# Recurrence of a hybrid block: scores and value products as three rounded matmul passes in place of fp32 ones

## The edit

Scores and value products are issued as three passes over rounded operands. Queries and keys are split into a head and a rest by GpSimd, one head of the recurrence at a time. The values are rounded by ScalarE as it evacuates them, and VectorE subtracts to get their rest. The decays are written straight into a packed buffer of probabilities; after the last probability of a head ScalarE rounds the buffer in three chunks and VectorE subtracts in three chunks, and TensorE's value products wait for all three. The value rows are 258 wide (two columns of ones). ScalarE's squares of row tile t move behind the absolute values of the denominators of tile t + 1.

```diff
@@ -30,7 +30,10 @@
 CW = S + TAPS - 1
-VW = HD + 1
+VW = HD + 2
+PROB_AT = {(0, 0): 0, (1, 0): 512, (0, 1): 640, (1, 1): 1024, (0, 2): 1280, (1, 2): 1536, (0, 3): 1920, (1, 3): 2048}
+PROB = 2560
+CHUNKS = ((0, 1024), (1024, 1536), (1536, PROB))
 COL_U, COL_ZA, COL_QK, COL_V, COL_O, COL_ZB, COL_GATES, COL_GA, COL_GB = (
...
@@ -169,13 +172,21 @@
         qkT = at("qkT", [P, 2 * KT, S], R1)
-        vrow = at("vrow", [P, TT, HEADS * VW], R3)
         ogT = at("ogT", [P, KT, S], R0)
-        decay = at("decay", [P, 4, S], OP)
-        prob = at("prob", [P, 2, TT, S], OP + 8 * K)
-        hrow = at("hrow", [P, TT, HD], OP + 24 * K)
-        hfwd = at("hfwd", [P, 2, HD], OP + 28 * K)
-        hsq = at("hsq", [P, HD], OP + 30 * K)
+        v_hi = at("v_hi", [P, TT, HEADS * VW], R3, F32R)
+        v_lo = [at(f"v_lo{h}", [P, TT, HD], place, F32R)
+                for h, place in enumerate((R0 + 4 * K, R0 + 8 * K, R0 + 12 * K, OP + 28 * K))]
+        qk_lo = at("qk_lo", [P, 2 * KT, S], R1, F32R)
+        places = [(OP + 20 * K, OP + 24 * K)] + [(R1 + 4 * K * h, R2 + 4 * K * h) for h in range(HEADS - 1)]
+        qk_hi = [[at(f"{n}_hi{h}", [P, 2, S], place, F32R) for n, place in zip("qk", pair)] for h, pair in enumerate(places)]
+        prob = at("prob", [P, PROB], OP)
+        prob_lo = at("prob_lo", [P, PROB], OP, F32R)
+        prob_mid = at("prob_mid_hi", [P, S], OP + 13 * K, F32R)
+        prob_hi = [[at(f"prob_first_hi{h}", [P, 2 * S], first, F32R), prob_mid,
+                    at(f"prob_last_hi{h}", [P, 2 * S], last, F32R)] for h, (first, last) in enumerate(places)]
+        hrow = at("hrow", [P, TT, HD], OP + 16 * K)
+        hfwd = at("hfwd", [P, 2, HD], OP + 10 * K)
+        hsq = at("hsq", [P, HD], OP + 12 * K)
         gbT = at("gbT", [P, KT, S], R2)
...
@@ -371,6 +386,15 @@
+        def heads_tiles(h):
+            return slice(2 * h, 2 * h + 2), slice(KT + 2 * h, KT + 2 * h + 2)
+        def piece(d, j):
+            lo, hi = (P * j, S) if d == 0 else (0, P * (j + 1))
+            return lo, hi, slice(PROB_AT[d, j], PROB_AT[d, j] + hi - lo)
         def tr_bank(k):
...
@@ -650,6 +674,14 @@
             split_narrow(0, 16, [(8 * d + 4 * kind, 64 * kind + 32 * d, 4) for d in range(2) for kind in range(2)])
+            pool.wait_ge(silu_ready, 2 * KT)
+            for h in range(HEADS):
+                if h:
+                    pool.wait_ge(s_ready, TT * h)
+                for part, tiles in enumerate(heads_tiles(h)):
+                    step(nc.gpsimd.tensor_scalar(qk_hi[h][part][:], qkT[:, tiles, :], 1.0, 1.0, ALU.mult, ALU.mult))
+                    nc.gpsimd.tensor_tensor(qk_lo[:, tiles, :], qkT[:, tiles, :], qk_hi[h][part][:].bitcast(F32),
+                                            ALU.subtract).then_inc(qk_split, 1)
             for name in ("e_z", "e_out"):
...
@@ -824,17 +856,23 @@
                     out_, src = dst[:, t, cols], wide_bank(a, t)
-                    if dst is vrow:
+                    if dst is v_hi:
                         out_, src = (z.rearrange("p (h c) -> p h c", h=2) for z in (out_, src))
                         out_ = out_[:, :, 0:HD]
                     ins = nc.scalar.activation(out_, src, ACT.Copy)
-                    if t % 2:
+                    if dst is v_hi:
+                        ins.then_inc(v_hi_ready, 1)
+                    elif t % 2:
                         ins.then_inc(acc_free, 1)
                     if t == 2:
                         weight_heads(mid)
+            def heads_of_probabilities(h):
+                act.wait_ge(p_ready, TT * (h + 1))
+                for c, (lo, hi) in enumerate(CHUNKS):
+                    nc.scalar.activation(prob_hi[h][c][:], prob[:, lo:hi], ACT.Copy).then_inc(prob_hi_ready, 1)
             for c in range(2):
                 weight_heads(n0 + 2 * c + 2)
-                rows_of_values(a0 + 2 * c, vrow, slice(2 * c * VW, 2 * c * VW + 2 * VW), n0 + 2 * c + 3)
+                rows_of_values(a0 + 2 * c, v_hi, slice(2 * c * VW, 2 * c * VW + 2 * VW), n0 + 2 * c + 3)
...
@@ -842,15 +880,20 @@
                         seen["exp"] += 1
-                        w = S - P * j if d == 0 else P * (j + 1)
                         act.wait_ge(arg_ready, n + 1)
-                        tile = decay[:, n % 4, 0:w]
+                        tile = prob[:, piece(d, j)[2]]
                         nc.scalar.activation(tile, tile, ACT.Exp, scale=-1.0).then_inc(d_ready, 1)
             n0, a0, _ = plan["ozb"]
             decays()
+            heads_of_probabilities(0)
             for h in range(HEADS):
                 a = a0 + 2 * h
+                def square_of_row(t):
+                    act.wait_ge(hb_ready, TT * h + t + 1)
+                    nc.scalar.activation(hsq[:], hrow[:, t, :], ACT.Square,
+                                         accum_out=small[:, t:t + 1]).then_inc(hssq_ready, 1)
                 act.wait_ge(acc_free, a)
...
@@ -860,12 +903,12 @@
                                          ACT.Abs).then_inc(den_ready, 1)
+                    if t:
+                        square_of_row(t - 1)
                     act.wait_ge(rden_ready, i + 1)
                     nc.scalar.activation(hfwd[:, t % 2, :], aux[:, b, 0:HD], ACT.Copy,
                                          scale=small[:, 16 + 2 * (t % 2):17 + 2 * (t % 2)]).then_inc(hf_ready, 1)
-                    act.wait_ge(hb_ready, i + 1)
-                    nc.scalar.activation(hsq[:], hrow[:, t, :], ACT.Square,
-                                         accum_out=small[:, t:t + 1]).then_inc(hssq_ready, 1)
+                square_of_row(TT - 1)
                 act.wait_ge(hssq_ready, TT * (h + 1))
...
@@ -877,6 +920,8 @@
                     nc.scalar.activation(bank, bank, ACT.Silu).then_inc(zb_ready, 1)
+                if h + 1 < HEADS:
+                    heads_of_probabilities(h + 1)
                 weight_heads(n0 + 2 * h + 3)
...
@@ -1251,20 +1296,18 @@
             n0, _, units = plan["v"]
-            step(v.memset(vrow[:, :, :].rearrange("p t (h c) -> p t h c", h=HEADS)[:, :, :, HD:VW], 1.0))
+            ones = v_hi[:, :, :].rearrange("p t (h c) -> p t h c", h=HEADS)[:, :, :, HD:VW]
+            step(v.memset(ones.bitcast(F32), 1.0))
             def decay_args(h, j):
-                if TT * h + j >= 2:
-                    dve.wait_ge(p_ready, TT * h + j - 1)
                 for d in range(2):
-                    lo, hi = (P * j, S) if d == 0 else (0, P * (j + 1))
+                    lo, hi, cols = piece(d, j)
                     w = hi - lo
                     dve.wait_ge(rowmax_in, 32 * (h + 1))
                     mask = masks1[:, 0, 0:w] if d == 0 else masks1[:, 1, S - w:S]
-                    v.scalar_tensor_tensor(decay[:, seen["arg"] % 4, 0:w], rowmax_all[:, d, lo:hi], gcol[:, j, d, h:h + 1],
+                    v.scalar_tensor_tensor(prob[:, cols], rowmax_all[:, d, lo:hi], gcol[:, j, d, h:h + 1],
                                            mask, ALU.subtract, ALU.max).then_inc(arg_ready, 1)
-                    seen["arg"] += 1
...
@@ -1276,15 +1319,35 @@
                         n = 2 * (TT * h + j) + d
-                        lo, hi = (P * j, S) if d == 0 else (0, P * (j + 1))
+                        lo, hi, cols = piece(d, j)
                         dve.wait_ge(d_ready, n + 1)
-                        ins = v.scalar_tensor_tensor(prob[:, d, j, lo:hi], aux[:, 2 + j % 2, lo:hi], HD ** -0.5,
-                                                     decay[:, n % 4, 0:hi - lo], ALU.mult, ALU.mult)
+                        ins = v.scalar_tensor_tensor(prob[:, cols], aux[:, 2 + j % 2, lo:hi], HD ** -0.5,
+                                                     prob[:, cols], ALU.mult, ALU.mult)
                     ins.then_inc(p_ready, 1)
-            weight_rests(n0 + units + 1)
+            def rests_of_probabilities(h):
+                dve.wait_ge(p_ready, TT * (h + 1))
+                for c, (lo, hi) in enumerate(CHUNKS):
+                    dve.wait_ge(prob_hi_ready, len(CHUNKS) * h + c + 1)
+                    v.tensor_tensor(prob_lo[:, lo:hi], prob[:, lo:hi], prob_hi[h][c][:].bitcast(F32),
+                                    ALU.subtract).then_inc(prob_split, 1)
+            a0 = plan["v"][1]
+            for c in range(2):
+                weight_rests(n0 + 2 * c + 2)
+                for t in range(TT):
+                    dve.wait_ge(v_hi_ready, TT * c + t + 1)
+                    for e in range(2):
+                        h = 2 * c + e
+                        ins = v.tensor_tensor(v_lo[h][:, t, :], wide_bank(a0 + 2 * c, t)[:, HD * e:HD * e + HD],
+                                              v_hi[:, t, VW * h:VW * h + HD].bitcast(F32), ALU.subtract)
+                    if t % 2:
+                        ins.then_inc(acc_free, 1)
+                    if t == 2:
+                        weight_rests(n0 + 2 * c + 3)
             dve.wait_ge(consts_in, 32)
             probabilities(0)
+            rests_of_probabilities(0)
```

(25 more changed lines are left out.)

## The program it belongs to

```python
qk = silu(centred_depthwise_conv(concatenate([q, k]), conv_qk_w, conv_qk_b))   # 512 x 2048
...
# one direction, per head; d holds the decays exp(b_l - b_s + log_i_s - m_l)
scores = jnp.einsum('bhcld,bhcsd->bhcls', qc, kc) * d
num = jnp.einsum('bhcls,bhcsd->bhcld', scores, vc) + inter_scale[..., None] * num_inter
den = jnp.sum(scores, axis=-1) + inter_scale * den_inter
h = num / jnp.maximum(jnp.abs(den), jnp.exp(-m_t))[..., None]
...
hb = h_fwd + h_bwd
hb = hb * lax.rsqrt(jnp.mean(hb * hb, axis=-1, keepdims=True) + EPS)
```

## The kernel as it stood

| What | Value |
|---|---|
| Median of the timed runs | 1169.5 us (1168.2 to 1169.57) |
| The profiled execution's own time | 1169.33 us |
| Its span | 1167.5 us |
| TensorE matmul busy | 1151.1 us (99%), 5994 instructions |
| VectorE busy | 621.2 us (53%) |
| ScalarE busy | 564.7 us (48%) |
| GpSimd busy | 139.9 us (12%), none of it between 290 and 500 us |
| Granted TensorE clock | full in all 40 slices |
| DMA | 92 GB/s over the span |
| Share of TensorE in the chain that ended last | 96% |
| Last probabilities of head 0 | two VectorE products from 350.45 us, 0.89 us together |
| Start of the values of heads 0 and 1 | 355.87 and 394.11 us, 38.2 us apart |
| Values of head 0, first row tile | TensorE starts at 355.71 us; ScalarE reads its result at 358.07 us; VectorE has added the two directions at 359.74 us |

### Its profile

The page is one execution under the profiler, slowest core; times in us unless marked ns, Lnnn a source line. Parts: engine busy times, 40 slices in busy tenths (PEclk is TensorE's granted clock), DMA queues, the critical chain, the costliest instruction groups (busy, mean ns, idle before and its releaser), DMA issues.

```text
span 1167.5 us, 15209 instructions
## 1 busy us (share of the span) xinstructions
PE 1151.1 (99%) x5994; PEld 945.5 (81%) x5994; DVE 621.2 (53%) x1121; ACT 564.7 (48%) x988; POOL 139.9 (12%) x153
## 2 busy tenths in 40 slices
PE   6999999999999999999999999999999999999998
PEld 5888888888877877888889888777788888888777
DVE  5484523588534355424548654677445664266631
ACT  5533431234344545633236566777433667367620
POOL 1000000000000000000000003434223000523522
PEclk9999999999999999999999999999999999999999
DMA  5323323323331221233345233212223324122221
GB/s 189 119 82 108 101 80 113 106 75 108 126 91 37 90 90 36 91 108 106 120 150 144 73 99 81 74 38 73 73 72 111 107 74 136 39 74 84 68 73 72
DMA packets 108078, 107.87 MB, mean 92 GB/s; under 512 B 18076, under 2 KB 93212, under 8 KB 108008
## 3 DMA queue, kind: packets, MB, share of 16 engines
q1 hardware_dynamic: 106648, 101.73, 28.4%
q10 hardware_dynamic: 1360, 5.18, 1.2%
HBM read 104.64 MB, written 2.25 MB: 92 GB/s over the span
## 4 chain that ended last, share of the span: by engine, by line
PE 96%; DVE 1%; DMA 1%; ACT 1%; issue 0%; SPq 0%; DVEq 0%; ACTq 0%
PE acc L1606 24%; PE acc L1608 24%; PE acc L1607 24%; PE acc L1955 3%; PE aux L1987 3%; PE aux L1788 3%; PE aux L1975 3%; PE aux L1774 2%; PE aux L1606 2%; PE aux L1608 2%; PE aux L1607 2%; PE aux L1698 1%; PE aux L1838 1%; PE aux L1837 1%; DMA ident<-consts_dram 1%; DMA raw<-w_out_dram 1%
## 5 line engine op out<-in xcount | busy, mean ns | idle before, releaser
L1606 PE MATMUL acc<-ht_hi,whi 128*128 128x512 f32 x728 | 288.3, 396 | 1.0 <-DVE ht_lo L1101 1.0
L1608 PE MATMUL acc<-ht_hi,wlo 128*128 128x512 f32 x728 | 283.4, 389 | 0.0
L1607 PE MATMUL acc<-ht_lo,whi 128*128 128x512 f32 x728 | 283.3, 389 | 0.0
L1077 DVE TENSOR_TENSOR wlo<-raw,whi 128x2048 fp32r<-128x2048 f32 x68 | 155.6, 2288 | 123.0 <-ACT whi L695 116.3
L620 POOL TENSOR_SCALAR whi<-raw 128x512 fp32r<-128x512 f32 x68 | 47.4, 697 | 968.2 <-DMA raw<-e_w_in_dram 722.0
L1606 PEld LDWEIGHTS acc<-ht_hi,whi 128*128 128x128 f32 x728 | 136.7, 188 | 31.5 <-issue 3.1
L1607 PEld LDWEIGHTS acc<-ht_lo,whi 128*128 128x128 f32 x728 | 136.7, 188 | 29.6 <-issue 1.9
L1608 PEld LDWEIGHTS acc<-ht_hi,wlo 128*128 128x128 f32 x728 | 136.6, 188 | 28.5
L695 ACT ACTIVATE whi<-raw 128x2048 fp32r<-128x2048 f32 x68 | 129.9, 1910 | 51.8 <-DMA raw<-w_in_dram 23.3
L621 POOL TENSOR_TENSOR wlo<-raw,whi 128x512 fp32r<-128x512 f32 x68 | 88.6, 1303 | 5.7
L1606 PE MATMUL acc<-whi,ht_hi 128*128 128x512 f32 (+1 forms) x224 | 83.9, 375 | 0.3 <-DVE orow L1358 0.3
(11 more groups left out here) (231 smaller groups left out, 1828.9 us busy)
## 6 DMA issues: line engine op xcount, KB each, us to landing
raw<-w_in_dram SPq DMA_DIRECT2D x72, 512.0 KB, 4.6
raw<-o_w_in_dram SPq DMA_DIRECT2D x28, 512.0 KB, 4.7
raw<-e_w_in_dram SPq DMA_DIRECT2D x14, 512.0 KB, 4.9
raw<-w_proj_pool_dram SPq DMA_DIRECT2D x8, 512.0 KB, 4.0
raw<-w_proj_mlstm_dram SPq DMA_DIRECT2D x8, 512.0 KB, 4.0
raw<-w_out_dram SPq DMA_DIRECT2D x8, 512.0 KB, 4.6
raw<-o_w_out_dram SPq DMA_DIRECT2D x8, 512.0 KB, 4.8
raw<-e_w_in_dram SPq DMA_DIRECT2D x14, 256.0 KB, 4.0
```

What stands on the lines that cost most here:

```text
L1077: v.tensor_tensor(wlo[:, slot, :], raw[:, slot, :], whi[:, slot, :].bitcast(F32), ALU.subtract).then_inc(w_split, 1)
L1606: mm(out_, w_hi_, x_hi, start=first, stop=False)
L1607: mm(out_, w_hi_, x_lo, start=False, stop=False)
L1608: return mm(out_, w_lo_, x_hi, start=False, stop=last)
```

## Forecast, written ahead of the run

TensorE was taken to bound the kernel where the change acts. Scores save 5.7 us and values 5.9 us, together 11.6 us or 1158 us; 1 us added for losses gives 1159 us, between 1156.5 and 1163.

## Measured

Run time stayed within half a per cent, down by 0.44%.

The changed kernel takes 1163.91 us (median of 6 runs, 1162.85 to 1164.01) against 1168.9 us before, a ratio of 0.9956 with a 95% interval of 0.9945 to 0.9967. It is faster by 5.0 us, half of the 10.5 us that were forecast, and its time lies above the range of 1156.5 to 1163 us. Its profiled span is 1162.1 us.

A forecast was written before the change was run, and what follows sets the result against it.

The forecast's parts named there:

- The passes saved: TensorE's score and value matmuls in the recurrence: 5.7 us saved over eight score blocks, 5.9 us on values, 11.6 us together.
- about 0.2 us a head for banks that come free late: Value products: row tiles shorten to 1.8 us while freeing a bank takes 1.7 us after the tile, losing perhaps 0.2 us.
- Head 0 waits at most half a microsecond: Before head 0's values: 3.9 us of rounding and subtraction behind a 0.9 us product, against 5.46 us from last score block.
- the smaller losses: Other give-backs, such as banks freed late within the values; with head 0's wait they were entered as 1 us.
- GpSimd's deadline: GpSimd's split of a head's queries and keys takes at most 10.4 us, under a stretch of some 38 us per head.
- VectorE has room: VectorE, like ScalarE, was said to have room for its added work; no separate size given.
- Later heads wait for nothing: Values of heads after head 0: their probabilities are ready a whole unit earlier, so no wait like head 0's.
- Head 0's own split: GpSimd's split of head 0's queries and keys, at most 10.4 us, was said to fall beside the value projections.
- The other side: Probabilities' split stands whole before every head's values: 15.6 us lost against 11.6 us saved, about 1173.5 us; slower had chance 0.03.

## Review

### Why the prediction was wrong

The forecast was 1159 us, faster by 10.5 us, and the kernel came to 1163.9 us against 1168.9: the direction held, the gain was half of what was forecast.

**The main cause of the shortfall.** While VectorE subtracts the rounded probabilities of head 0, its inputs both in SBUF, GpSimd splits the queries and keys of head 1, reading SBUF too, and the two take turns by whole instructions. The three subtractions take 2.60, 1.52 and 3.35 us instead of 1.23, 0.68 and 1.22. They end at 357.93 us, and TensorE waits 4.15 us before the first value pass. The wait brings the clock down to 1.2 GHz for 13 passes. With the split of head 1 taken out and its buffers zeroed, the kernel took 1157.31 us, 6.6 us less; with GpSimd kept busy there by memsets alone, which only write, it took 1157.51 us. In neither did TensorE wait there.

**The passes saved: right.** Scores were to save 0.7 us a block and values 1.45 us a head, 11.6 us together, less about 0.2 us a head for banks that come free late. A block of scores takes 2.72 us instead of 3.43. Where nothing holds them, the values of head 0 take 360.91 - 353.48 = 7.43 us, instead of 8.67, so they save 1.24 us, the 1.45 less the 0.2. Without the split of head 1 the whole kernel is 11.55 us faster than before. Some 0.7 us of that are not the saved passes. From the first scores to the last transposes of the recurrence the two traces differ by 10.9 us. Another 0.8 us stands between them from the start, where the first projection pass begins at 15.29 us instead of 16.09: the opening transposes go over from 0.21 us each to 0.11 sooner. No run shows that the change brings this.

**Head 0 waits at most half a microsecond: the step that failed.** It was worked out from a subtraction at 1.2 us and a rounding of 2.7 us, mean durations that hold without GpSimd's reads beside them, and with the smaller losses it entered the sum as 1 us. Measured were a wait of 4.15 us and 1.38 us of slower passes behind it. The durations are right when GpSimd is idle: without the split of head 1 the last subtraction takes 1.22 us, and the three run from 350.32 to 353.29 us, done 0.19 us before TensorE needs them. What was missed is that GpSimd starts on head 1 at the very moment at which the scores of head 0 end, which is also when the probabilities are rounded. The forecast looked only at GpSimd's deadline (its work is done by 356.85 us and needed at 372.33, so that was right) and not at whose instructions it would hold. "VectorE has room", by its busy share, was true and did not help.

**The price of the wait.** Against the run without the split of head 1, the values of head 0 start at 358.08 us instead of 353.48, 4.60 us later, and take 366.89 - 358.08 = 8.81 us instead of 7.43, 1.38 us more. Together 5.98 us; the scores of head 1 start at 372.33 us instead of 366.35. Of this, 0.29 us stood between the two traces already at the score blocks of head 0, 0.26 of it since the first projection pass of the kernel. The kernel before reached the scores of head 1 at 369.81 us: at that point the changed kernel is 2.5 us behind, and by the last transposes of the recurrence it is 5.6 us ahead, so it earns about 8 us in heads 1 to 3. The medians of the changed kernel and of the one without the split differ by 6.6 us. The last 0.6 us lie behind the recurrence, mostly in TensorE's waits for ScalarE's probabilities in the attention layers, 1.8 us against 1.2; why these differ is not shown.

**The price is a matter of overlap.** With the keys' split alone moved behind the subtractions the wait was 1.2 us, the clock stayed full, and the kernel took 1160.18 us. With the whole split moved it took 1160.98 us. There the split met VectorE's operations on the denominators, 128 x 2 elements with both inputs in SBUF: one of them took 2.26 us instead of 0.15, and TensorE waited 2.5 us in all for banks to come free, in the trace of an execution of 1159.46 us. Both do all the work, so the moment at which the split starts is alone worth 2.9 to 3.7 us.

**Later heads wait for nothing: right.** They were said to have their probabilities a whole unit of projections earlier. The subtractions of heads 1 and 2 are stretched as much (2.14, 1.53 and 3.41 us for head 1), but those of head 1 end at 392.89 us and TensorE comes at 395.01. Before the values of head 0 there is no such spare time, because its probabilities are made only 24 passes ahead. Head 0's own split fell beside the value projections, as forecast: it met one of VectorE's subtractions of weights, which took 3.85 us instead of 2.29, and TensorE waited for neither.

**The other side** was that the split of the probabilities would hold every head by its own length of 3.9 us. It holds none by that: without the split of head 1 beside it, it ends 0.19 us before the values of head 0 are due.

The Trainium skill states the rule in "SBUF — State Buffer", section "Who interferes with whom": a VectorE instruction with two SBUF inputs contends with a GpSimd instruction that reads SBUF and not with one that only writes it, and the ports that the two share are an exclusive lock. The runs agree: an operation of 0.15 us took 1.28 and 2.26 us beside GpSimd's subtractions and ended with them, and beside memsets it took 0.16 us and a subtraction of 1.23 us was unchanged. The same section says that with at most one SBUF input, outside its modes with two ports, VectorE does not contend. The trace agrees: the last two products of probabilities, one input in PSUM, take 0.89 us together beside GpSimd's rounding, and 0.89 us in the run without the split, where GpSimd is idle.

### What to carry to other kernels

Before giving work to an idle GpSimd, ask when it starts, and which VectorE instructions with both inputs in SBUF run at that time on the path; a check of its deadline is not enough, and even a tiny instruction waits out the rest of GpSimd's current one (0.15 us became 2.26). Where a step must be quick, keep GpSimd's reads out of its stretch, give it writes alone (memsets cost nothing here), or let VectorE read one input from PSUM, as the products of probabilities do (0.89 us beside GpSimd's rounding and without it). Price a new chain with durations taken under the load that the change itself brings.

### What had not been expected of the hardware

- VectorE and GpSimd alternate instruction by instruction, and what each does while it has its turn is about as fast as ever: GpSimd's rounding of 1024 columns took 2.02 us when it came second (1.06 alone), 0.90 us of it after VectorE's instruction had ended; VectorE's subtraction of 512 columns took 1.52 us (0.68 alone), 0.53 us of it after GpSimd's.
- A wait of TensorE of 4.15 us was followed by 3 us at half clock, four waits of 1.0 to 1.4 us by none. The tenths of the profile page's clock line showed nothing of it.
- Passes of 256 and 258 columns, each with its own weight load of 0.19 us, follow one another at 0.12 us also where three operands are mixed; two fp32 records of 257 columns took 0.43 us.
